# Expert weights loaded one expert at a time, in 16 KB runs to a partition, in a decoder layer with 32 experts

## What was changed

A 2 MB chunk no longer holds the same 128 rows of w1 (or 256 rows of w2) for both experts of a pair, but 256 rows of w1 (512 of w2) of one expert. So a partition gets one run of 16 KB, which is two adjacent rows of w1 or four of w2, where it had two runs of 8 KB. Chunks 2q and 2q+1 are the two experts' shares of the same rows; TensorE waits for both before it uses either, and works through them in the same number of matmuls as before. It signals the two as used together: `w1_used` after every second step of w1 and `w2_used` once in a pair of experts. The channels in the steps are interleaved to match: step k of w1 takes every second channel of a block of 256, step k of w2 every fourth of a block of 512. The gather and the transpose pick their columns with strides of 2 and 4 (they were 1 and 2).

```diff
-        def w2_rows(k):
+        def act_rows(k):
+            first = k // 4 * 4 * P + k % 4
+            return slice(first, first + 4 * P - 3, 4)
+
+        def rows_of(k):
             first = k // 2 * 2 * P + k % 2
             return slice(first, first + 2 * P - 1, 2)
...
                 if j < W1_CHUNKS:
-                    sp_.dma_start(dst.rearrange("p (e n) -> p e n", e=2),
-                                  moe_w1[0, bass.ds(i * 2, 2), j * P:(j + 1) * P, :]
-                                  .rearrange("e p n -> p e n")).then_inc(slot_full[s], 16)
+                    first = 2 * P * (j // 2)
+                    sp_.dma_start(dst.rearrange("p (e n) -> p e n", e=1),
+                                  moe_w1[0, bass.ds(i * 2 + j % 2, 1), first:first + 2 * P, :]
+                                  .rearrange("e (p k) n -> p e (k n)", k=2)).then_inc(slot_full[s], 16)
                     return
-                first = 2 * P * (j - W1_CHUNKS)
-                sp_.dma_start(dst.rearrange("p (e n) -> p e n", e=2),
-                              moe_w2[0, bass.ds(i * 2, 2), first:first + 2 * P, :]
-                              .rearrange("e (p k) n -> p e (k n)", k=2)).then_inc(slot_full[s], 16)
+                first = 4 * P * ((j - W1_CHUNKS) // 2)
+                sp_.dma_start(dst.rearrange("p (e n) -> p e n", e=1),
+                              moe_w2[0, bass.ds(i * 2 + j % 2, 1), first:first + 4 * P, :]
+                              .rearrange("e (p k) n -> p e (k n)", k=4)).then_inc(slot_full[s], 16)
 
             def wait_used(g, j):
-                if j < W1_CHUNKS - 1:
-                    sp_.wait_ge(w1_used, g * (W1_CHUNKS - 1) + (j + 1))
-                elif j == W1_CHUNKS - 1:
+                if j < W1_CHUNKS - 2:
+                    sp_.wait_ge(w1_used, g * (W1_CHUNKS // 2 - 1) + (j // 2 + 1))
+                elif j < W1_CHUNKS:
                     sp_.wait_ge(hidden_full, g * 4 + 4)
-                elif j < PAIR_CHUNKS - 1:
-                    sp_.wait_ge(w2_used, g * (W2_CHUNKS - 1) + (j - W1_CHUNKS + 1))
+                elif j < PAIR_CHUNKS - 2:
+                    sp_.wait_ge(w2_used, g + 1)
                 else:
                     sp_.wait_ge(y_full, g * 2 + 2)
...
-                                      xn2[:, t, (4 * j + c) * P:(4 * j + c + 1) * P], sel[:, t, :],
+                                      xn2[:, t, rows_of(4 * j + c)], sel[:, t, :],
...
                     for k in range(W1_CHUNKS):
-                        s_ = SLOT_OF[odd * PAIR_CHUNKS + k]
-                        w = expert_slot(odd, k).rearrange("p (e n) -> p e n", e=2)
-                        pe.wait_ge(slot_full[s_], slot_fill(g, odd, k))
+                        w = [expert_slot(odd, k // 2 * 2 + e).rearrange("p (k n) -> p k n", k=2) for e in range(2)]
+                        if k % 2 == 0:
+                            for j in (k, k + 1):
+                                pe.wait_ge(slot_full[SLOT_OF[odd * PAIR_CHUNKS + j]], slot_fill(g, odd, j))
...
-                                last = mm(H[b][s, :], xgT[:, k, s], w[:, e, b * NB:(b + 1) * NB],
+                                last = mm(H[b][s, :], xgT[:, k, s], w[e][:, k % 2, b * NB:(b + 1) * NB],
...
-                        if k < W1_CHUNKS - 1:
+                        if k % 2 and k < W1_CHUNKS - 1:
                             last.then_inc(w1_used, 1)
...
-                                      actS[:, w2_rows(4 * j + c)], ident[:])
+                                      actS[:, act_rows(4 * j + c)], ident[:])
...
                     for m in range(W2_CHUNKS):
-                        s_ = SLOT_OF[odd * PAIR_CHUNKS + W1_CHUNKS + m]
-                        w = expert_slot(odd, W1_CHUNKS + m).rearrange("p (e k n) -> p e k n", e=2, k=2)
-                        pe.wait_ge(slot_full[s_], slot_fill(g, odd, W1_CHUNKS + m))
+                        pair_ = W1_CHUNKS + m // 2 * 2
+                        w = [expert_slot(odd, pair_ + e).rearrange("p (k n) -> p k n", k=4) for e in range(2)]
+                        if m % 2 == 0:
+                            for j in (pair_, pair_ + 1):
+                                pe.wait_ge(slot_full[SLOT_OF[odd * PAIR_CHUNKS + j]], slot_fill(g, odd, j))
...
-                                    last = mm(Y[half][s, :], actT[:, k, s], w[:, e, kk, half * NB:(half + 1) * NB],
+                                    last = mm(Y[half][s, :], actT[:, k, s], w[e][:, k % 4, half * NB:(half + 1) * NB],
...
-                        if m < W2_CHUNKS - 1:
+                        if m == 1:
                             last.then_inc(w2_used, 1)
```

## The program it belongs to

```python
def moe_ffn(xn, router_w, router_b, w1, b1, w2, b2):
    ...
    def step(acc, blk):
        e, tok, g = blk
        h = x_pad[tok] @ w1[e] + b1[e]          # w1[e]: 1024 x 2048
        y = clamped_swiglu(h) @ w2[e] + b2[e]   # w2[e]: 1024 x 1024
        return acc.at[tok].add(y * g[:, None].astype(y.dtype)), None
```

## Baseline

| | us |
|---|---|
| median of 3 runs | 1269.09 (1268.94 to 1269.58) |
| profiled execution | 1269.87 |
| its span | 1268.1 |
| TensorE matmuls busy | 1133.1 (89% of the span) |
| VectorE busy | 419.1 (33%) |
| ScalarE busy | 266.9 (21%) |
| chain that ended last: TensorE | 47% of the span |
| chain that ended last: DMA | 35% |
| HBM read | 447.89 MB, 354 GB/s over the span |

### Its profile

One profiled execution on the slowest core, in us unless ns is written; L12 is line 12 of the kernel. 1 busy time (PEld: TensorE's weight loads), 2 busy tenths in 40 slices (PEclk: granted clock), 3 DMA queues, 4 the chain that ended last, 5 costly groups with the idle time before them and its releaser, 6 DMA issues.

```text
span 1268.1 us, 15350 instructions
## 1 busy us (share of the span) xinstructions
PE 1133.1 (89%) x6050; PEld 588.8 (46%) x6050; DVE 419.1 (33%) x680; ACT 266.9 (21%) x445; POOL 166.8 (13%) x89
## 2 busy tenths in 40 slices
PE   6899899989999999989898989898888988898985
PEld 6898788987444343323333333333232323232332
DVE  6998674265222111211212121211111212122223
ACT  6366475431021010201011010101010102020101
POOL 5333435350000000000000000000000000000000
PEclk9899899998999999999999999999999999999998
DMA  8444232497899999999999999999999999999993
GB/s 259 153 173 162 104 134 100 168 346 315 329 420 421 422 421 421 422 421 422 421 422 420 422 421 422 420 422 421 422 421 422 422 421 422 420 422 421 422 420 135
DMA packets 80185, 449.41 MB, mean 354 GB/s; under 512 B 8180, under 2 KB 10316, under 8 KB 31000
## 3 DMA queue, kind: packets, MB, share of 16 engines
q1 hardware_dynamic: 78680, 447.76, 86.7%
q10 hardware_dynamic: 1472, 1.20, 0.3%
HBM read 447.89 MB, written 1.05 MB: 354 GB/s over the span
## 4 chain that ended last, share of the span: by engine, by line
PE 47%; DMA 35%; SPq 9%; DVE 4%; ACT 3%; issue 2%; POOL 0%; DVEq 0%; ACTq 0%
DMA arena<-in_moe_w 19%; DMA ring<-in_moe_w 16%; PE bank L902 11%; PE bank L856 10%; SPq L398 9%; PE bank L815 5%; PE bank L590 5%; PE bank L592 5%; PE bank L591 5%; PE bank L784 1%; ACT high_w L974 1%; PE bank L886 1%; ACT arena L1147 1%; DVE arena L1316 1%; PE bank L657 1%
## 5 line engine op out<-in xcount | busy, mean ns | idle before, releaser
L856 PE MATMUL bank<-ring,arena 128*64 128x512 f32 x1536 | 348.8, 598 | 58.2 <-DMA ring<-in_moe_w 58.2
L856 PEld LDWEIGHTS bank<-ring,arena 128*64 128x64 f32 x1536 | 102.8, 136 | 284.5 <-issue 175.2
L902 PE MATMUL bank<-ring,arena 128*64 128x512 f32 x768 | 173.6, 597 | 0.0
L568 POOL TENSOR_TENSOR arena<-arena 128x512 f32<-128x512 f32 x32 | 42.1, 1317 | 904.4 <-ACT arena L1162 904.4
L856 PE MATMUL bank<-arena 128*64 128x512 f32 x512 | 116.7, 598 | 28.9 <-DMA arena<-in_moe_w 28.9
L1162 ACT ACTIVATE arena<-arena 128x512 f32<-128x512 f32 x32 | 20.2, 630 | 552.8 <-DVE arena L1537 552.8
L590 PE MATMUL bank<-xnH,high_w 128*128 128x256 f32 x384 | 112.8, 294 | 4.9 <-issue 4.4
L330 POOL TENSOR_TENSOR low_w<-ring,high_w 128x2048 fp32r<-128x2048 f32 x20 | 96.1, 4803 | 147.0 <-ACT high_w L974 147.0
L1559 DVE SCALAR_TENSOR_TENSOR yL<-bank,slot_gate,yH 128x512 fp32r<-128x512 f32 x32 | 24.0, 751 | 274.9 <-ACT yH L1172 274.1
L592 PE MATMUL bank<-xnH,low_w 128*128 128x256 f32 x384 | 109.7, 286 | 0.0
L591 PE MATMUL bank<-xnL,high_w 128*128 128x256 f32 x384 | 109.7, 286 | 0.0
(11 more groups left out here) (217 smaller groups left out, 1197.2 us busy)
## 6 DMA issues: line engine op xcount, KB each, us to landing
ring<-in_moe_w SPq DMA_DIRECT2D x144, 2048.0 KB, 32.3
arena<-in_moe_w SPq DMA_DIRECT2D x48, 2048.0 KB, 32.6
ring<-in_w_in SPq DMA_DIRECT2D x13, 2048.0 KB, 8.1
ring<-in_w_attn_proj SPq DMA_DIRECT2D x2, 2048.0 KB, 7.6
ring<-in_w_rec_proj SPq DMA_DIRECT2D x2, 2048.0 KB, 7.8
ring<-in_w_out SPq DMA_DIRECT2D x2, 2048.0 KB, 8.7
ring<-in_w_in SPq DMA_DIRECT2D x2, 1024.0 KB, 6.7
arena<-in_x SPq DMA_DIRECT2D x2, 512.0 KB, 3.7
```

Source lines behind the costliest of these rows:

```text
L568: pl.tensor_tensor(sig[:, c], glu[:, c], sig[:, c], ALU.mult) \
L856: last = mm(H[b][s, :], xgT[:, k, s], w[:, e, b * NB:(b + 1) * NB], start=False, stop=(k == W1_CHUNKS - 1))
L902: last = mm(Y[half][s, :], actT[:, k, s], w[:, e, kk, half * NB:(half + 1) * NB], start=False, stop=(k == DC - 1))
```

## Timing with the edit

New time over old: 0.9962, so close to no change.

| | before | after |
|---|---|---|
| median, us | 1269.11 (1267.8 to 1269.58, 8 runs) | 1264.32 (1260.28 to 1267.1, 8 runs) |
| span of the profiled execution, us | 1268.1 | 1263.2 |
| TensorE's granted clock, mean | 0.984 | 0.974 |

The ratio of the times is 0.9962, with a 95% interval of 0.9951 to 0.9972: the change makes the kernel 4.8 us faster, beyond the noise. The prediction had 1270.3 us, no change.

The account below looks back on a forecast made before the run. The prediction took the expert stage to be bound by its transfers from about 340 us. Rate -5.4, start +3.5 and end +3.6 summed to +1.7 us; leaning a little under gave 1270.3 us, no change, within 1262 to 1276.

Parts of the forecast that it names:

- the mechanism: Expert stage's weight stream: halving the number of runs removes half of the fixed cost each carries, some 3.7 ns a run.
- the rate term: Expert stage's stream: 16 KB runs go at 424 GB/s, 0.6% of 920 us of stream, an estimated 5.4 us removed.
- the 2 KB point of the fit: Input projection's 2 KB runs at about 407 GB/s, 80.5 ns a run, set against the experts' 8 KB runs at 421.
- strongest way to a faster kernel: Expert stream: a run's fixed cost several times 3.7 ns; a 1.6% gain would give 1261.5 us; faster had chance 0.27.
- a lean of half a microsecond: Forecast total: the sum was +1.7 us, with the rate the loosest term, so it leaned a little under, to 1270.3 us.
- The slower start: Start of the expert stage: first release comes after two chunks instead of one, so the stream resumes about 3.5 us later.
- later releases: Expert stage after the first slot release: further releases come before the queue runs dry; no time added.
- The longer end: After the last w1 wait: both chunks of the last pair wait, about 7.3 us of matmuls instead of 3.65, 3.6 more.

## Review

### Why the prediction was wrong

**The main cause: each contiguous run carries a fixed 9.2 ns in the time of its DMA engine, and the change halves the number of runs.** The prediction had the mechanism and the wrong size. It took 3.7 ns, hence 424 GB/s and 5.4 us; the stream went from 421 to 428 GB/s, and the part of it between the two ends took 891.1 us instead of 903.1, 12.0 us less. With runs of 8 KB and all else as after the change, the rate was 421 GB/s again and the kernel took 1279.2 us, 14.9 more than the 1264.3 of the changed kernel. With runs of 4 and 2 KB (the same matmuls and bytes, the weights in other places of a slot) it fell to 409 and 386.5 GB/s, and the kernel took 1305.7 and 1359.7 us, one run each. What in the chip takes the 9.2 ns no run here shows.

**The step that failed is the size of the rate term, -5.4 us where the stream gave -12.0, and in it the 2 KB point of the fit.** The prediction read 407 GB/s from slices of 0.85 us in short bursts of the input projection and set it against the long stream of 8 KB runs. A long stream of 2 KB runs goes at 386.5. The fixed cost is the small difference of two numbers: 407 GB/s is 80.5 ns a run, 386.5 is 84.8, and those 4 ns more than double it, from 3.7 to 9.2. The figure couldn't carry a term that decides the sign. The prediction had named this as its strongest way to a faster kernel (a fixed cost of several times its figure) and had let it into its sum only as a lean of half a microsecond. The view of the windows already gave warning: for the same bursts it reads 403 and 379 GB/s, depending on which few microseconds are taken (in the kernel before; the second window takes in the start of its burst):

```profile
32.00:36.00 4.00, 4.00 (x35) 4.00 (x35) 3.96 (x2) 1.11 (x2) 3.41 (x1) 1.00 1.05 403
42.50:47.50 5.00, 2.27 (x10) 2.30 (x11) 5.00 (x3) 0.87 (x1) 4.05 (x1) 0.63 1.02 379
```

That spread alone is 81 to 86 ns a run, so a fixed cost of some 5 to 12 ns and a rate with 16 KB of 425 to 429 GB/s: a range from no change to clearly faster. The records of single transfers in the trace before gave more. Their median durations, from the kernel before:

```
run      records   median ns
1 KB      2048      46
2 KB     20172      84
4 KB       512     159
8 KB     49169     314
```

From 2 to 8 KB they give 7.3 ns fixed, and from 2 to 4 KB, both loaded outside the long stream, 9 ns. So the trace before held nearly the right figure where two lengths were read under like conditions.

The short bursts are quicker than a long stream of 2 KB runs, by the rate (403 GB/s over 4 us against 386.5) and by the records (median 84 ns against 88). Why stays open.

**The slower start was right.** The prediction gave 3.5 us because the first release now comes after two chunks. The first load of the loop follows the first expert matmul by 7.2 us instead of 3.8, 3.4 us more. A small miss beside it: later releases were to come before the queue ran dry. The second one didn't quite; in the kernel after, the stream dips:

```profile
336.00:340.00 4.00, 4.00 (x20) 1.53 (x20) 1.85 (x4) 0.00 (x0) 0.00 (x0) 1.00 0.95 356
340.00:344.00 4.00, 4.00 (x20) 1.29 (x18) 0.00 (x0) 0.00 (x0) 0.00 (x0) 1.00 0.93 375
```

The kernel before has 422 and 424 GB/s in the same two windows. At 428 GB/s the dip is about 1.2 us of missing transfers. It explains most of why the stream gained 12.0 us and not the 13.4 that the two rates give for its 378 MB (180 loads).

**The longer end was right in kind and too small.** The prediction gave 3.6 us for the 16 more matmuls behind the last wait for w1; the end grew by 5.4. The rest is mostly the clock. TensorE now waits once for two chunks instead of twice for one, so its pauses are longer. The waits of TensorE from 400 to 1225 us (in total, times, longest us), in the kernel before:

```profile
PE bank L856 <- DMA ring<-in_moe_w: 58.2, 73, 1.7
PE bank L856 <- DMA arena<-in_moe_w: 27.3, 25, 1.7
```

and after:

```profile
PE bank L863 <- DMA arena<-in_moe_w: 38.5, 23, 3.1
PE bank L863 <- DMA ring<-in_moe_w: 37.5, 22, 3.1
```

After most of the longer pauses the granted clock is halved for a while. Between 400 and 1225 us the kernel after has fourteen waits of 2.5 to 3.1 us; nine of them are followed by a stretch at 0.50, the last one among them, and five are not. The kernel before, with no wait over 1.7 us, has none. In the kernel after (the third number from the end is the clock), after a wait of 2.8 us that ends at about 686 us, then a stretch of 100 us that holds a wait of 3.0 us and no fall, then the last wait, of 3.0 us, which ends at 1218.3 us:

```profile
684.00:686.00 2.00, 0.10 (x2) 0.13 (x4) 0.00 (x0) 0.00 (x0) 0.00 (x0) 0.94 0.99 422
686.00:688.00 2.00, 2.00 (x6) 0.72 (x8) 1.09 (x2) 0.00 (x0) 0.00 (x0) 0.50 1.00 426
688.00:690.00 2.00, 2.00 (x8) 0.57 (x6) 0.00 (x0) 0.00 (x0) 0.00 (x0) 0.71 1.02 434
...
700.00:800.00 100.00, 90.99 (x420) 35.55 (x422) 17.19 (x30) 9.86 (x15) 2.75 (x2) 1.00 1.01 428
...
1216.00:1218.00 2.00, 0.00 (x0) 0.00 (x0) 0.00 (x0) 0.00 (x0) 0.00 (x0) 1.00 1.02 430
1218.00:1220.00 2.00, 1.68 (x4) 0.59 (x6) 1.10 (x2) 0.00 (x0) 0.00 (x0) 0.56 1.00 426
1220.00:1222.00 2.00, 2.00 (x8) 0.69 (x6) 0.00 (x0) 0.00 (x0) 0.00 (x0) 0.59 1.02 434
```

0.50 is the level of 1.2 GHz, 1.00 that of 2.4. In the middle this costs nothing, since the transfers set the pace there and keep theirs (422 to 434 GB/s in these rows). Behind the last wait it does: the 32 matmuls took 8.72 us instead of the 7.02 that 32 take at full clock, 1.7 us. With 8 KB runs and slots waited for and freed in twos they took 8.55, so this belongs to the use in twos and not to the rate. As not every such wait is followed by a fall, an execution that is spared it after the last one is possible; only one execution of each kernel is traced.

**The sum.** The stream gave 12.0 us, the start took 3.4 and the end 5.4: 3.2 us faster. The other 1.7 us between the two profiled executions lie before the first expert matmul and aren't the change's. How much of the 4.8 us between the medians is the change's isn't shown beyond that: the eight executions of the changed kernel spread from 1260.28 to 1267.1 us. Setting the ends against the rate was right, and the undersized rate tipped the sum: with 9.2 ns in place of 3.7 the prediction's own sum is -13.6 + 3.5 + 3.6 = -6.5 us, faster. It is not the measured -3.2 because the end cost 1.8 us more and the stream gave 1.6 less.

### What to carry to other kernels

Where a long stream of loads sets the pace, count its contiguous runs: here every run cost 9.2 ns on one of 16 engines besides its bytes, 3% at 8 KB and 1.5% at 16 KB. Take the fixed cost from two long streams, or from records of two lengths that were loaded under like conditions (9 ns here), and give it the error of its sources before it decides a sign. Coarser hand-over (two slots waited for and freed together) is paid for at both ends of the stream and in longer pauses of TensorE: with 8 KB runs it cost 9.6 us in all and brought nothing.

### What the runs showed of the hardware

- The per-byte part of a run is 0.03685 ns on each of 16 engines, that is 434 GB/s for runs without end. The Trainium skill, "DMA: Bandwidth & Descriptors", section Specifications, gives the fabric's ceiling as 435 GB/s; the slope of these streams agrees.
- The fixed part is 9.2 ns a run and engine, 13.4 us' worth of this kernel's stream between 8 and 16 KB. The Trainium skill, "DMA: Bandwidth & Descriptors", section "Why small descriptors are slow (HBM only)", tells of a fixed overhead of about 3 cycles a packet, in an example where a cycle moves 32 bytes, and of 32 bytes of descriptor metadata. At 0.03685 ns a byte those 96 + 32 bytes are 4.7 ns, an estimate from that section; the streams show about twice as much, and the measurement decides.
- Waits of TensorE up to 1.7 us left its granted clock at 1.00 from 600 to 700 us of the kernel before; of fourteen waits of 2.5 to 3.1 us in the changed kernel nine were followed by 0.50 and five were not. The Trainium skill, "TensorE: Matmul & The Clock Gate", Part 1, says that a monitor sets the clock by how busy the array has been recently; the trace agrees in that the clock fell only after the longer pauses.
- Alternating the two halves of the array's columns was worth a factor of 1.9 in the matmuls (3.65 against 7.01 us for sixteen), and 405 us of the kernel when it was lost.
- A queue that holds up the issuing engine doesn't seem to slow the transfers by that: the rate was 421 GB/s with issues of 4.2 us (median, kernel before) and with issues of 0.37 us (median with 8 KB runs and slots freed in twos, where a third of the issues still took over 1 us).
